# A two-layer decoder trunk on one core: the mixer's convolution on VectorE, norms by block, banks exchanged, and products on the identity matrix in the opening and the norms

## The chip, the core and the metric

The kernel runs on one of the eight cores of a Trainium2 chip. The metric is the device time of one execution in microseconds (us); of several runs the median counts. A core has five engines with queues of their own: TensorE (PE in the profile), VectorE (DVE), ScalarE (ACT), GpSimd (POOL) and SyncE (SP), which here only issues transfers. Engines meet through semaphores: `wait_ge(s, n)` holds an engine's queue until `s` has reached `n`, `then_inc` raises it when an instruction is done. `step(...)` waits for the engine's own instruction.

## What is computed

A residual stream of 256 tokens by 1024 features goes through two layers and a last RMS norm, all in float32:

```
h = RMSNorm(x); z = h @ W_in  -> [x_lru 512 | y_gate 512 | c_q 256 | c_kv 128 | k_rope 32]
group A: causal depthwise conv(4) of x_lru -> RG-LRU scan -> * gelu(y_gate)
         (gates r, i = sigmoid of a block-diagonal product of the conv's result)
group B: q = W_uq RMSNorm(c_q), [k_nope|v] = W_ukv RMSNorm(c_kv), rope, causal softmax attention, 8 heads
x += concat(A, B) @ W_out
x += FFN(RMSNorm(x)): layer 0 dense SwiGLU (2816), layer 1 top-2-of-8 expert SwiGLU (1792)
```

The convolution is `y[t] = w0*x[t-3] + w1*x[t-2] + w2*x[t-1] + w3*x[t] + b` for each of the 512 channels.

## The kernel before, in words

**Weights.** SP loads them in chunks of up to 1 MB into seven slots `raw`. ACT rounds a chunk to `w_hi` (`hi(first, c)`, L664), DVE subtracts to `w_lo` (`lo(first, c)`, L908), PE multiplies: `three` (L1277 to L1279) makes every product of three in the narrower type, low by high, high by low, high by high. `w_hi` and `w_lo` have three slots, so `hi` of a chunk waits until PE has used the chunk three before it. The mixer has twelve chunks: 0 and 1 the latent part of W_in, 2 and 3 x_lru, 4 and 5 W_uq and W_ukv, 6 and 7 y_gate, 8 to 11 W_out. The order of everything is written out by hand, engine by engine; an engine runs its own list strictly in order.

**Opening.** SP loads x in two blocks of 128 tokens, the first chunk, then nine parameter vectors as rows of one tile. PE waits for all nine (`rows_in`), turns them (L1368), DVE copies them to `params` (L928) and only then scales the two blocks (L914).

**Norm.** `norm` has four stations for each block b: ACT sums squares (L670), POOL makes rstd (L590, L591), DVE scales (L914), PE turns eight tiles of 128 columns by a product with the identity (`norm_turn`, L1362). Then, a pair of tiles at a time, ACT writes `act_hi` (L680) and DVE `act_lo` (L921), and PE may multiply. There are four of them and a last one: k = 0 (opening), 1 (before the dense FFN), 2 (before layer 1), 3 (before the experts). Before k = 1, 2, 3 DVE adds the product sums of both blocks to the stream (L1106, L1119), behind `lo` of the first two chunks of the next stage. `first_block_summed` says that block 0's sums are complete, `used` that block 1's are.

**Mixer.** After the latent products DVE copies q, k, v out of the banks and applies rope. ACT copies x_lru to `xl` (L723); POOL makes the convolution of it: sixteen tensor_scalar (L614, L616), then three additions of 1024 columns (L618 to L620), which raise `conv_done`. The attention loop has a pass for each head, with these steps in different passes at a time: PE turns q and k (L1460, L1462), DVE copies them (L1032), PE scores (L1471, L1472), DVE mask and maximum (L1040), ACT exponentials (L788), PE turns the probabilities (L1481), ACT copies them (L797), PE values (L1488 to L1490). In passes 0 and 1 PE also does chunk 7; in passes 2 to 5 it does a gate product (L1451), all four in bank 5, each waiting until ACT has read the one before (L749). ACT further has the decays (L761, L766), the tanh of gelu (L776), and hi(9), hi(10). POOL does the rest of gelu and the gated input. After pass 8 the heads are split (`o_split`, L801, L1058) and the output product begins (L1277).

**Experts.** From 467 us on, PE runs the experts' products, to the end.

## Time and profile before

| | |
|---|---|
| timed runs, median of 3 | 983.63 us (981.81 to 985.16) |
| profiled execution, its own time / its span | 987.18 us / 985.4 us |
| busy: PE, PEld, DVE, ACT, POOL | 903.9 (92%), 778.0, 714.3 (72%), 593.9, 99.3 us |
| chain that ended last | PE 84%, POOL 6%, DVE 4%, ACT 4% |
| a split: L664 ACT and L908 DVE, 2048 columns | 1.9 and 2.28 us (means) |
| DMA | 237.35 MB, mean 241 GB/s |

PE is the engine that does the arithmetic; PEld is its loading of weights, which overlaps. The page's slices of the span (24.6 us each) show where PE is idle: in tenths

```profile
PE   4966979999999896776999999999999999999995
PEclk9989989999999798895999999999999999999998
```

The first slices are opening, layer 0's mixer and its norm; slices 14 to 19 are the norm before layer 1, layer 1's mixer and the routing. PEclk is the clock that TensorE was granted; a dip stands behind idle time.

### The profile page before, as it was taken

Reading aid. Unit: us, or ns where it says so; the run is one execution under the profiler, and the core shown is the slowest. Engines: PE = TensorE matmul, PEld = TensorE weight load, DVE = VectorE, ACT = ScalarE, POOL = GpSimd, SP = SyncE. Lnnn points to the kernel's source line nnn. Section 1 sums busy time; section 2 is a strip of 40 time slices with the busy share of each in tenths; the row PEclk is TensorE's granted clock in tenths of the full one; section 3 lists DMA queues with packets and bytes.
Section 4 is the critical chain, followed back from the end, with each engine's and each line's share of the span. In section 5 each row is a group of like instructions: output and inputs, shape, how many; then the busy total and the mean of one; then the engine's idle time right before and its main releaser. Section 6 shows DMA issues by size and latency. Waiting matters only on the chain.

```text
span 985.4 us, 14084 instructions
## 1 busy us (share of the span) xinstructions
PE 903.9 (92%) x4961; PEld 778.0 (79%) x4961; DVE 714.3 (72%) x851; ACT 593.9 (60%) x686; POOL 99.3 (10%) x118
## 2 busy tenths in 40 slices
PE   4966979999999896776999999999999999999995
PEld 4965779999998795664888888888888888888884
DVE  4644555445445464366899999999999999999985
ACT  6536443433443445535677777787777767777773
POOL 1483000000000176210000000000000000000000
PEclk9989989999999798895999999999999999999998
DMA  9503635565553441232699999999999999999971
GB/s 319 202 1 121 231 128 173 179 206 172 191 178 103 165 164 52 85 117 71 207 360 353 353 352 340 355 346 343 353 344 349 355 337 352 341 350 356 345 247 43
DMA packets 174210, 237.35 MB, mean 241 GB/s; under 512 B 9830, under 2 KB 149196, under 8 KB 174172
## 3 DMA queue, kind: packets, MB, share of 16 engines
q1 hardware_dynamic: 173996, 236.27, 70.6%
q0 software_dynamic: 176, 0.56, 0.2%
q8 instruction: 25, 0.41, 0.2%
q14 instruction: 13, 0.11, 0.0%
HBM read 235.75 MB, written 1.05 MB: 240 GB/s over the span
## 4 chain that ended last, share of the span: by engine, by line
PE 84%; POOL 6%; DVE 4%; ACT 4%; issue 1%; SPq 0%; DMA 0%; POOLq 0%; ACTq 0%; DVEq 0%
PE bank L1277 25%; PE bank L1279 25%; PE bank L1278 25%; PE bank L1605 2%; PE bank L1340 1%; PE bank L1451 1%; POOL ta L616 1%; POOL ts L616 1%; DVE w_lo L908 1%; POOL xc L620 1%; ACT pr L788 1%; POOL gg L616 1%; ACT w_hi L664 1%; PE bank L1616 1%; PE bank L1617 1%
## 5 line engine op out<-in xcount | busy, mean ns | idle before, releaser
L908 DVE TENSOR_TENSOR w_lo<-raw,w_hi 128x2048 fp32r<-128x2048 f32 (+2 forms) x225 | 511.6, 2280 | 145.2 <-ACT w_hi L664 144.8
L664 ACT ACTIVATE w_hi<-raw 128x2048 fp32r<-128x2048 f32 (+2 forms) x225 | 426.7, 1901 | 155.9 <-PE bank L1279 153.2
L1277 PE MATMUL bank<-w_hi,act_lo 128*128 128x512 f32 (+1 forms) x544 | 215.7, 397 | 12.3 <-DVE act_lo L1058 7.5
L1279 PE MATMUL bank<-w_hi,act_hi 128*128 128x512 f32 (+1 forms) x544 | 213.7, 393 | 0.0
L1278 PE MATMUL bank<-w_lo,act_hi 128*128 128x512 f32 (+1 forms) x544 | 213.6, 393 | 0.0
L1277 PE MATMUL bank<-act_hi,w_lo 128*128 128x256 f32 x480 | 136.6, 285 | 0.7 <-DVE act_lo L921 0.7
L1277 PE MATMUL bank<-w_hi,sm_lo 128*128 128x512 f32 (+1 forms) x336 | 135.8, 404 | 0.7 <-DVE w_lo L908 0.7
L1278 PE MATMUL bank<-act_lo,w_hi 128*128 128x256 f32 x480 | 135.8, 283 | 0.0
L1279 PE MATMUL bank<-act_hi,w_hi 128*128 128x256 f32 x480 | 135.8, 283 | 0.0
L1277 PEld LDWEIGHTS bank<-w_hi,act_lo 128*128 128x128 f32 x544 | 104.2, 192 | 35.9 <-issue 11.9
L1279 PE MATMUL bank<-w_hi,sm_hi 128*128 128x512 f32 (+1 forms) x336 | 130.8, 389 | 0.0
L1278 PE MATMUL bank<-w_lo,sm_hi 128*128 128x512 f32 (+1 forms) x336 | 130.0, 387 | 0.0
L1279 PEld LDWEIGHTS bank<-w_hi,act_hi 128*128 128x128 f32 x544 | 104.2, 191 | 20.7
L1278 PEld LDWEIGHTS bank<-w_lo,act_hi 128*128 128x128 f32 x544 | 104.3, 192 | 19.8
L1277 PEld LDWEIGHTS bank<-act_hi,w_lo 128*128 128x128 f32 x480 | 92.0, 192 | 2.0 <-issue 1.0
L1278 PEld LDWEIGHTS bank<-act_lo,w_hi 128*128 128x128 f32 x480 | 92.0, 192 | 0.5
L1279 PEld LDWEIGHTS bank<-act_hi,w_hi 128*128 128x128 f32 x480 | 92.0, 192 | 0.0
L590 POOL TENSOR_SCALAR mean<-ssq 128x1 f32<-128x1 f32 x10 | 3.2, 325 | 775.7 <-ACT xn L670 775.7
L1277 PEld LDWEIGHTS bank<-w_hi,sm_lo 128*128 128x128 f32 x336 | 63.6, 189 | 13.5 <-issue 2.1
L1279 PEld LDWEIGHTS bank<-w_hi,sm_hi 128*128 128x128 f32 x336 | 63.0, 188 | 13.8
L1278 PEld LDWEIGHTS bank<-w_lo,sm_hi 128*128 128x128 f32 x336 | 63.4, 189 | 10.8
L484 ACT ACTIVATE sm_hi<-bank 128x256 fp32r<-128x256 f32 x56 | 21.6, 386 | 52.9 <-PE bank L1340 52.9
...
## 6 DMA issues: line engine op xcount, KB each, us to landing
...
```

The source lines that it names most:

```text
L484: act.activation(sm_hi[:, s % SLOTS, 0, :], bank[6 + s % 2][:, 0:FW], ACT.Copy).then_inc(hidden_hi_made, 1)
L616: ins = pool.tensor_scalar(tap[:, t, :], src, params[:, w:w + 1], None, ALU.mult)
L620: pool.tensor_tensor(xc[:], xc[:], gg[:], ALU.add).then_inc(conv_done, 1)
L664: act.activation(w_hi[:, split_slot(first, c), 0:width], raw[:, raw_slot(first, c), 0:width], ACT.Copy).then_inc(hi_made, 1)
L788: ins = act.activation(pr[:, h % 2, c0:c1], pr[:, h % 2, c0:c1], ACT.Exp, scale=-1.0, bias=nmx[:, h % 2, j:j + 1], accum_out=rs[:, j, h:h ...
L908: dve.tensor_tensor(w_lo[:, s, 0:width], raw[:, raw_slot(first, c), 0:width], w_hi[:, s, 0:width].bitcast(F32), ALU.subtract).then_inc(lo_ ...
L1277: pe.matmul(o, a_l, b_h, start=start, stop=False, **k)
L1278: pe.matmul(o, a_h, b_l, start=False, stop=False, **k)
L1279: return pe.matmul(o, a_h, b_h, start=False, stop=stop, **k)
L1340: ins = pe.transpose(bank[6 + s % 2][:, j * P:(j + 1) * P], h[:, j, :], ident[:])
L1451: ins = pe.matmul(bank[5][:, (t % 2) * SEQ:(t % 2 + 1) * SEQ], gate_bd[:, w, t, :], xc[:, t, :], start=True, stop=True)
L1605: ins = pe.matmul(bank[kt // 4][:, (kt % 4) * P:(kt % 4 + 1) * P], xg[k][:, b, f], s[:, b, :], start=(k == 0 and b == 0 and kt % 4 == 0), ...
```

## The change

1. Opening: ACT issues five of the nine parameter rows ahead of its own work, SP the other four behind the first chunk, which comes in three transfers; its first half is split on its own. DVE scales both blocks first and copies the parameters after. PE makes six products `ident` by `ident` first (`keep_busy`), turns block 0, then the parameters, then block 1. The angles are computed behind split 2; split 1 stands in the middle of `norm_split`.
2. The convolution leaves POOL: DVE makes tap 3 when `xl` is there, taps 2 and 1 in pass 0 of the attention loop, tap 0 in pass 1, one tensor_scalar and three scalar_tensor_tensor for each tile of 256 columns.
3. Gate products of tiles 2 and 3 go to bank 7 instead of bank 5 and wait for no reading of the ones in bank 5. hi(10) moves from pass 6 to 8, lo(8) and lo(9) move one pass later, lo(10) behind the first product of the gated input.
4. Norms 1, 2 and 3: DVE adds and scales block 0 before it adds block 1; lo of the next stage's second chunk stands behind the second addition. For this `norm_turn` and the sums of the stage before use different banks: layer 1's mixer has all its banks exchanged (`layer_banks`), as has the dense FFN, and `NORM_BANK` says where a norm turns to.
5. Norms 1, 2 and 3: PE makes twelve products `ident` by `ident` between the turning of the two blocks. Their result is overwritten.

PE's order in the opening; `xn` is the scaled stream, `yg` holds the rows. Before:

```order
L1368 MATMUL bank<-ident,yg 128x102
L1362 MATMUL bank<-ident,xn 128x128 x16
L1277 MATMUL bank<-w_hi,act_lo 128x416
L1278 MATMUL bank<-w_lo,act_hi 128x416
L1279 MATMUL bank<-w_hi,act_hi 128x416
```

Now:

```order
L1403 MATMUL bank<-ident 128x128 x6
L1412 MATMUL bank<-ident,xn 128x128 x8
L1417 MATMUL bank<-ident,yg 128x102
L1412 MATMUL bank<-ident,xn 128x128 x8
L1320 MATMUL bank<-w_hi,act_lo 128x416
```

The turning of the parameters has moved from the head of the list between the two blocks, and six products stand ahead.

DVE's order from split 7 into pass 2 of the attention loop (`qkT` the copy for the scores, `pr,nmx` mask and maximum, `xc` the convolution). Before:

```order
L908 TENSOR_TENSOR w_lo<-raw,w_hi 128x2048
L1032 COPY qkT<-bank 96x512 x2
L1040 ISA pr,nmx<-bank,mask 128x128
L1040 ISA nmx 128x1
L1040 ISA pr,nmx<-bank,mask 128x256
L1040 ISA nmx 128x1
L1032 COPY qkT<-bank 96x512
```

Now:

```order
L918 TENSOR_TENSOR w_lo<-raw,w_hi 128x2048
L1073 COPY qkT<-bank 96x512
L1034 SCALAR_TENSOR_TENSOR xc<-xl,params,xc 128x256 x8
L1073 COPY qkT<-bank 96x512
L1081 ISA pr,nmx<-bank,mask 128x128
L1081 ISA nmx 128x1
L1081 ISA pr,nmx<-bank,mask 128x256
L1081 ISA nmx 128x1
L1034 SCALAR_TENSOR_TENSOR xc<-xl,params,xc 128x256 x4
L1073 COPY qkT<-bank 96x512
```

Twelve instructions of the convolution stand between the copies; the first four are ahead of split 6.

DVE's order in the norm before the dense FFN (`xs` the stream). Before:

```order
L1095 TENSOR_TENSOR act_lo<-ts,act_hi 128x512
L908 TENSOR_TENSOR w_lo<-raw,w_hi 128x2048 x2
L1106 TENSOR_TENSOR xs<-xs,bank 128x512 x4
L914 TENSOR_SCALAR xn<-xs,rstd 128x1024 x2
L921 SCALAR_TENSOR_TENSOR act_lo<-bank,params,act_hi 128x256 x8
```

Now:

```order
L918 TENSOR_TENSOR w_lo<-raw,w_hi 128x2048
L927 TENSOR_TENSOR xs<-xs,bank 128x512 x2
L923 TENSOR_SCALAR xn<-xs,rstd 128x1024
L927 TENSOR_TENSOR xs<-xs,bank 128x512 x2
L918 TENSOR_TENSOR w_lo<-raw,w_hi 128x2048
L923 TENSOR_SCALAR xn<-xs,rstd 128x1024
L937 SCALAR_TENSOR_TENSOR act_lo<-bank,params,act_hi 128x256 x8
```

The scaling of block 0 has moved ahead of the addition of block 1, and one of the two splits behind it.

```diff
+        def load_rows(eng, first, last):
+
+            r0 = 0
...
+                if first <= i < last:
+                    eng.dma_start(rows[r0:r0 + v.shape[0], :], v).then_inc(rows_in, 16)
+                r0 += v.shape[0]
...
-                dve.tensor_tensor(two(hid), two(sg), bank[5 + 2 * (s % 2)][:], ALU.mult).then_inc(hidden_ready, 1)
+                dve.tensor_tensor(two(hid), two(sg), bank[1 + 2 * (s % 2)][:], ALU.mult).then_inc(hidden_ready, 1)
...
             return finish, turned
+
+        NORM_BANK = (4, 4, 0, 0)
+
+        def layer_banks(l):
+
+            return [bank[i ^ (4 * l)] for i in range(8)]
...
+            _, k, src = next(iter(mix_sources(0)))
+            dst = raw[:, 0, 0:k * ZT].rearrange("p (k n) -> p k n", k=k)
+            sp.dma_start(dst[:, 0:2, :], src[:, 0:2, :]).then_inc(first_half_in, 16)
+            for k in (2, 3):
+                sp.dma_start(dst[:, k:k + 1, :], src[:, k:k + 1, :]).then_inc(landed[0], 16)
+            load_rows(sp, 5, 9)
...
-                pool.wait_ge(conv_input_copied, l + 1)
-                for j, tap in enumerate((ta, gg, ts, xc)):
-                    for t in range(LT):
-                        w = 32 + (l * CONV_W + j) * LT + t
-                        cb = 64 + l * LT + t
-                        src = xl[:, t, j:j + SEQ]
-                        if j == CONV_W - 1:
-                            ins = pool.tensor_scalar(tap[:, t, :], src, params[:, w:w + 1], params[:, cb:cb + 1], ALU.mult, ALU.add)
-                        else:
-                            ins = pool.tensor_scalar(tap[:, t, :], src, params[:, w:w + 1], None, ALU.mult)
-                step(ins)
-                pool.tensor_tensor(xc[:], xc[:], ts[:], ALU.add)
-                step(pool.tensor_tensor(gg[:], gg[:], ta[:], ALU.add))
-                pool.tensor_tensor(xc[:], xc[:], gg[:], ALU.add).then_inc(conv_done, 1)
-
...
             step = stepper(act, a_ch)
...
                 else:
-                    norm(0, lambda b: (x_in[b], 16))
-                    hi(first, 0, 4 * ZT)
+                    for b in range(NB):
+                        act.wait_ge(x_in[b], 16)
+                        square(b)
...
                     act.wait_ge(params_ready, 1)
-                norm_split(2 * l, l * KT)
+                norm_split(2 * l, l * KT, None if l else lambda: hi(first, 1, 4 * ZT))
+                hi(first, 2)
                 if l == 0:
-                    hi(first, 1, 4 * ZT)
 
                     act.activation(lru_c[:, 0, :], params[:, 88:96], ACT.Exp, scale=-1.0).then_inc(softplus_steps, 1)
                     act.wait_ge(softplus_steps, 1)
...
-                    dve.wait_ge(rstd_ready, NB * k + b + 1)
-                    dve.tensor_scalar(xn[:, b, :], xs[:, b, :], rstd[:, b:b + 1], None, ALU.mult).then_inc(block_normed, 1)
-
-            def norm_split(k, gain0):
+            def norm(k, b):
+                dve.wait_ge(rstd_ready, NB * k + b + 1)
+                dve.tensor_scalar(xn[:, b, :], xs[:, b, :], rstd[:, b:b + 1], None, ALU.mult).then_inc(block_normed, 1)
+
+            def add_sums(banks, b, added):
+                for j in range(2):
+                    ins = dve.tensor_tensor(xs[:, b, 512 * j:512 * j + 512], xs[:, b, 512 * j:512 * j + 512], banks[2 * b + j][:], ALU.add)
+                ins.then_inc(added, 1)
...
-
+                    for b in range(NB):
+                        norm(0, b)
+                    dve.wait_ge(params_turned, 1)
+                    dve.tensor_copy(params[:], bank[0][:, 0:102]).then_inc(params_ready, 1)
+                if l == 0:
+
+                    dve.wait_ge(first_half_hi_made, 1)
+                    dve.tensor_tensor(w_lo[:, 0, 0:2 * ZT], raw[:, 0, 0:2 * ZT], w_hi[:, 0, 0:2 * ZT].bitcast(F32),
+                                      ALU.subtract).then_inc(first_half_lo_made, 1)
+                    dve.wait_ge(hi_made, 1)
+                    dve.tensor_tensor(w_lo[:, 0, 2 * ZT:4 * ZT], raw[:, 0, 2 * ZT:4 * ZT], w_hi[:, 0, 2 * ZT:4 * ZT].bitcast(F32),
+                                      ALU.subtract).then_inc(lo_made, 1)
+                norm_split(2 * l, l * KT, None if l else lambda: lo(first, 1, 4 * ZT))
...
+
+                def conv(j):
+
+                    for t in range(LT):
+                        w = 32 + (l * CONV_W + j) * LT + t
+                        src = xl[:, t, j:j + SEQ]
+                        if j == CONV_W - 1:
+                            cb = 64 + l * LT + t
+                            ins = dve.tensor_scalar(xc[:, t, :], src, params[:, w:w + 1], params[:, cb:cb + 1], ALU.mult, ALU.add)
+                        else:
+                            ins = dve.scalar_tensor_tensor(out=xc[:, t, :], in0=src, scalar=params[:, w:w + 1], in1=xc[:, t, :],
+                                                           op0=ALU.mult, op1=ALU.add)
+                    if j:
+                        step(ins)
+                    else:
+                        ins.then_inc(conv_done, 1)
+
+                dve.wait_ge(conv_input_copied, l + 1)
+                conv(3)
                 lo(first, 6)
 
                 dve.wait_ge(used, first + 5)
                 for j in range(2):
                     ins = dve.tensor_copy(qcat[:, 0, 4 * j:4 * j + 4, :],
...
+                    if i == 0:
+                        conv(2)
+                        conv(1)
+                    if i == 1:
+                        conv(0)
+                    if i == 3:
                         lo(first, 8)
-                    if i == 4:
+                    if i == 5:
...
-                lo(first, 10)
...
+                lo(first, 10)
...
                 lo(f0, 0)
+                dve.wait_ge(first_block_summed, 2 * l + 1)
+                add_sums(bk, 0, mixer_added)
+                norm(2 * l + 1, 0)
+                dve.wait_ge(used, first + MIX_CHUNKS)
+                add_sums(bk, 1, mixer_added)
                 lo(f0, 1)
-                dve.wait_ge(first_block_summed, 2 * l + 1)
-                for b in range(NB):
-                    if b:
-                        dve.wait_ge(used, first + MIX_CHUNKS)
-                    for j in range(2):
-                        ins = dve.tensor_tensor(xs[:, b, 512 * j:512 * j + 512], xs[:, b, 512 * j:512 * j + 512], bank[2 * b + j][:], ALU.add)
-                    ins.then_inc(mixer_added, 1)
-                norm(2 * l + 1)
+                norm(2 * l + 1, 1)
...
+                    dve.wait_ge(first_block_summed, 2)
+                    add_sums(bank[4:], 0, dense_added)
+                    norm(2, 0)
+                    dve.wait_ge(used, FIRST["mix", 1])
+                    add_sums(bank[4:], 1, dense_added)
                     lo(FIRST["mix", 1], 1, 4 * ZT)
-                    dve.wait_ge(first_block_summed, 2)
-                    for b in range(NB):
...
+                    norm(2, 1)
...
+            def keep_busy(o, n):
+
+                for _ in range(n):
+                    pe.matmul(o, ident[:], ident[:], start=True, stop=True)
+
             def norm_turn(k):
                 for b in range(NB):
+                    if b and k:
+                        keep_busy(bank[NORM_BANK[k] + KT // 2 - 1][:, SEQ + P:2 * SEQ], 12)
                     pe.wait_ge(block_normed, NB * k + b + 1)
                     for kt in range(KT):
                         c = (kt % 2) * SEQ + b * P
-                        ins = pe.transpose(bank[4 - 4 * (k % 2) + kt // 2][:, c:c + P], xn[:, b, kt * P:(kt + 1) * P], ident[:])
+                        ins = pe.transpose(bank[NORM_BANK[k] + kt // 2][:, c:c + P], xn[:, b, kt * P:(kt + 1) * P], ident[:])
                         if b and kt % 2:
                             ins.then_inc(input_turned, 1)
+                    if b == 0 and k == 0:
+                        pe.wait_ge(rows_in, 16 * 9)
+                        pe.transpose(bank[0][:, 0:102], rows, ident[0:102, 0:102]).then_inc(params_turned, 1)
 
             pe.wait_ge(constants_made, 1)
-            pe.wait_ge(rows_in, 16 * 9)
-            pe.transpose(bank[0][:, 0:102], rows, ident[0:102, 0:102]).then_inc(params_turned, 1)
-            pe.wait_ge(params_ready, 1)
+            keep_busy(bank[1][:, 0:P], 6)
 
             for l in range(DEPTH):
                 first = FIRST["mix", l]
+                bk = layer_banks(l)
                 norm_turn(2 * l)
+                if l == 0:
+                    pe.wait_ge(params_ready, 1)
...
@@ -1445,10 +1505,10 @@
 
                 def gate_product(w, k):
 
-                    if w or k:
-                        pe.wait_ge(gates_read, 4 * l + 2 * w + k)
+                    if w:
+                        pe.wait_ge(gates_read, 4 * l + k + 1)
                     for t in (2 * k, 2 * k + 1):
-                        ins = pe.matmul(bank[5][:, (t % 2) * SEQ:(t % 2 + 1) * SEQ], gate_bd[:, w, t, :],
+                        ins = pe.matmul(bk[5 + 2 * k][:, (t % 2) * SEQ:(t % 2 + 1) * SEQ], gate_bd[:, w, t, :],
                                         xc[:, t, :], start=True, stop=True)
                     ins.then_inc(gates_summed, 1)
 
...
-                    if i == 2:
-                        pe.wait_ge(conv_done, l + 1)
-                        pe.wait_ge(gate_weights_in, 64 * (l + 1))
                     if 2 <= i <= N_HEADS + 1:
                         p_turn(i - 2)
                     if i == 3:
                         pe.wait_ge(gate_branch_copied, l + 1)
+                    if i == 7:
+                        pe.wait_ge(gates_read, 4 * l + 4)
                     if i >= 3:
                         values(i - 3)
+                    if i == 2:
```

## Rows read from the trace of the kernel before

**Rows 1.** Windows, the expert stage: busy time of PE, PEld, DVE, ACT, POOL; clock, DMA share, GB/s.

```profile
480.00:960.00 480.00, 480.00 (x2326) 394.42 (x2325) 446.01 (x423) 359.83 (x346) 0.00 (x0) 1.00 1.01 344
```

**Rows 2.** Waits of PE: engine, tile, line, waited for; us in total, times, longest.

```profile
PE bank L1362 <- DVE xn L914: 15.5, 5, 5.8
```

**Rows 3.** Timeline of PE, norm before layer 1: start, us, line, operation [idle before, releaser].

```profile
320.92 0.39 PE L1279 MATMUL bank<-w_hi,sm_hi 128*128 128x512 f32 x1
...
328.19 0.69 PE L1277 MATMUL bank<-w_hi,act_lo 128*128 128x416 f32 x1 [0.65 <-DVE act_lo L921]
...
334.22 0.37 PE L1279 MATMUL bank<-w_hi,act_hi 128*128 128x416 f32 x1
...
334.80 0.35 PE L1279 MATMUL bank<-w_hi,act_hi 128*128 128x416 f32 x1
334.99 0.35 PE L1277 MATMUL bank<-w_hi,act_lo 128*128 128x416 f32 x1
```

**Rows 4.** Timeline of the opening, ACT, POOL and PE.

```profile
5.38 1.06 ACT L670 ACTIVATE xn<-xs 128x1024 f32<-128x1024 f32 x1 [0.23 <-DMA xs<-in_x]
...
6.89 0.55 POOL L591 TENSOR_TENSOR rstd<-mean,mhalf 128x1 f32<-128x1 f32 x1
...
9.70 0.40 PE L1368 MATMUL bank<-ident,yg 102*128 102x102 f32 x1 [9.70 <-DMA yg<-in_kv_norm]
...
16.50 0.69 PE L1277 MATMUL bank<-w_hi,act_lo 128*128 128x416 f32 x1 [1.65 <-DVE act_lo L921]
```

**Rows 5.** Timeline of DVE, norm before the experts.

```profile
446.64 2.35 DVE L1127 TENSOR_TENSOR left<-xn,xg 128x1024 f32<-128x1024 f32 x2
448.92 3.21 DVE L921 SCALAR_TENSOR_TENSOR act_lo<-bank,params,act_hi 128x256 fp32r<-128x256 f32 x8
454.63 0.41 DVE L1130 COPY lgT<-bank 8x256 f32<-8x256 f32 x1 [2.50 <-PE bank L1279]
```

**Rows 6.** Timeline of DVE and ACT, layer 0's attention.

```profile
56.37 0.69 DVE L1032 COPY qkT<-bank 96x512 f32<-96x512 f32 x1 [2.87 <-PE bank L1462]
...
60.34 0.69 DVE L1032 COPY qkT<-bank 96x512 f32<-96x512 f32 x1 [2.67 <-PE bank L1462]
...
61.56 3.69 DVE L908 TENSOR_TENSOR w_lo<-raw,w_hi 128x2048 fp32r<-128x2048 f32 x1
...
78.89 0.40 ACT L788 ACTIVATE pr<-pr,nmx 128x128 f32<-128x128 f32 x1 [4.18 <-DVE nmx L1040]
...
79.78 0.81 ACT L749 ACTIVATE ta<-bank,lru_c 128x256 f32<-128x256 f32 x2
...
80.86 1.09 ACT L761 ACTIVATE tr<-ta,lru_c 128x256 f32<-128x256 f32 x2
...
99.12 1.22 DVE L1077 SCALAR_TENSOR_TENSOR tb<-ta,tb 128x1020 f32<-128x1020 f32 x1
```

**Rows 7.** Timeline of PE: ends of POOL's waits, first output products, both layers.

```profile
67.50 0.90 PE L1481 MATMUL bank<-ident,pr 128*128 128x128 f32 x3 [6.54 <-POOL xc L620]
...
97.16 0.47 PE L1277 MATMUL bank<-w_hi,act_lo 128*128 128x512 f32 x1 [2.18 <-DVE act_lo L1058]
...
380.24 0.90 PE L1481 MATMUL bank<-ident,pr 128*128 128x128 f32 x3 [6.54 <-POOL xc L620]
...
411.77 0.47 PE L1277 MATMUL bank<-w_hi,act_lo 128*128 128x512 f32 x1 [2.17 <-DVE act_lo L1058]
...
416.18 0.49 PE L1481 MATMUL bank<-ident,pr 128*128 128x128 f32 x3
```

**Rows 8.** Timeline of PE and DVE, norm before the dense FFN.

```profile
122.79 0.39 PE L1279 MATMUL bank<-w_hi,act_hi 128*128 128x512 f32 x1
...
124.72 2.47 DVE L1106 TENSOR_TENSOR xs<-xs,bank 128x512 f32<-128x512 f32 x4
...
129.61 0.75 DVE L914 TENSOR_SCALAR xn<-xs,rstd 128x1024 f32<-128x1024 f32 x1 [0.72 <-POOL rstd L591]
...
133.28 0.36 PE L1277 MATMUL bank<-act_hi,w_lo 128*128 128x256 f32 x1 [0.65 <-DVE act_lo L921]
```

175 lines of the change are left out of this document (89 added, 86 removed).

## The prediction

> **What bounds the kernel now.** I read the page's shares first: TensorE (PE) is busy 92% of the span and holds 84% of the chain that ended last. The stretches then show where that share is made: from 480 to 960 us PE has no idle time at the full clock, with DMA at 344 GB/s [rows 1]. That is half the run, the change does not touch it, and it moves forward or back as a whole with whatever comes before it. What can be won is the idle time of PE in the first 480 us. The waits of PE name it: 15.5 us for the normed blocks (L914, three norms and the opening) [rows 2], 9.7 for the last row of parameters [rows 4], and 6.5 in each layer for the convolution that POOL computes (L620) [rows 7]. To it comes what TensorE's clock costs after such a wait: 18 products of 416 columns took from 328.19 to 334.22, 0.335 us each (1.2 GHz), and then 0.19 (2.4 GHz) [rows 3].
>
> All sums below are made in the profiled execution, 987.2 us for a span of 985.4; the median of the three timed runs is 983.6, and I carry the difference of 3.6 to the end.
>
> **Opening.** Before, PE does nothing until all nine rows of parameters are in at 9.70; VectorE's (DVE) first act is to copy them, so both normed blocks wait too, though the second rstd stands at 7.44 [rows 4]. ACT splits the first chunk only when all of it has landed, too. First product: 16.50 [rows 4]. After: block 0 is normed from about 6.3, block 1 from 7.7 (0.1 to 0.3 later than the rstd of before, as ACT issues five rows ahead of its first square: five at SP's 0.3 to 0.5 us are some 2 us, and x lands only at 4.0). PE: eight transposes at 0.22 (3.65 us for 16 in the opening) 7.1 to 8.9, the parameters at about 9.3, eight more to 11.1. DVE then has both halves of the split (1.9 us together, page: 2.28 for 2048 columns) from 9.6 to 11.5, and one act_lo pair, 0.8 (3.21 for eight) [rows 5]. First product about 12.4: **4.1 us** earlier. The six products on the identity are ahead of it: one such f32 product of 128 columns has the two passes of the scores' product, 0.43 us at the low level, so 2.6 us from 4.2 to 6.8, while PE would wait anyway. If they bring the clock up earlier, up to eleven products of 0.35 become 0.19, 1.7 us; if parameters or first chunk land as late as before (9.6), the start is 13.4. Bounds 3 and 6; I take 4.5.
>
> **Convolution and attention.** POOL's 27 us of taps go. DVE has one tensor_scalar and three scalar_tensor_tensor for each of four tiles. The nearest row is act_lo, 0.40 us for 256 columns out of PSUM [rows 5]; from below, 1020 columns in 1.22 us make 0.31 for 256 [rows 6]. The first tap (four, 1 to 1.6 us) falls into DVE's idle time before split 6. Taps 2 and 1 (eight, 2.5 to 3.2 us) take the 2.87 that DVE is idle before the second qkT copy, tap 0 (1.2 to 1.6) the 2.67 before the third, at 60.34 [rows 6]; PE asks for the result at 61.0 (67.50 - 6.54) [rows 7]. If this cover were gone, all 16 at 0.40 would be 6.4 us on the path. So the wait of 6.5 goes wholly, and what is late next is ACT: in a pass it does the exponentials in 0.89 us, gate and copy of pT in 1.08, and a decay (four activations) in 2.2 [rows 6]. From 61.7, where its second exponentials start (unchanged), to its half of o_split(0) stand: a copy, the gate branch and a split, 0.4 + 0.95 + 1.92; six exponentials, 5.4; four gates with copies, 4.3, and one more copy, 0.4; two decays, 4.4; gelu 1.05; and 0.7 for handing over. That is 19.5, to 81.2. lo(8) will run beside POOL's gelu, as a split did beside its convolution in 3.69 us [rows 6] instead of 2.28 (page); 1.0 of the 1.4 reaches ACT. o_split on ACT and DVE (1.3) ends at 83.6, and the first product of the output matrix starts there instead of at 97.16 [rows 7]: **13.4 us** in layer 0. PE has 2.06 us of work in a pass and 1.0 for a gate product, so it is not the bound; that the gate products get a second bank takes away its waits of 1.5 us for ACT. hi(10), moved behind the exponentials of head 7, is ready when asked for.
> Layer 1 has the same order but took longer: from the end of POOL's wait (67.50 and 380.24) to that product it is 29.66 us against 31.53, and twelve products behind it took 4.4 us, where 0.23 each would make 2.7, through low clock [rows 7]. Half of these 3.5 I count as gained, as the chain is ACT's, whose instructions don't care for PE's clock: **15.1 us**. Bounds for both layers together: 20 (the two waits of 6.5, the gates, the low clock that follows the waits) and 34.
>
> **Norm before the dense FFN.** T, the last output product's end, is 123.2; before, split 1 of the next stage stands ahead of all additions, and the first product comes at 133.28, T + 10.1 [rows 8]. After: block 0 is added and normed before T. Block 1: additions 1.24 (2.47 for four), square to rstd 2.06 [rows 4, 8], and in this time the moved split, 2.29, so the norm starts at T + 3.65 and ends at T + 4.35. From the second norm's end to the product it took 2.9 with transposes at the low level; at the high one 2.5. T + 6.9: **-3.2 us**. The twelve identity products are 2.6 us at 0.22 between block 0's transposes and T + 3.7, hidden; at the low level they are 5.1 and end at T + 6.2, which costs 1.8 in each norm.
>
> **Norm before layer 1.** Here only one chunk lies behind first_block_summed: T is 321.3, block 0's additions begin at T - 2.7, and its norm, for which DVE waits in order, ends at T + 1.35. Only then block 1 is added: 1.24 + 2.06 + 0.7 gives T + 5.4, and the product T + 7.9, where it was T + 6.9 [rows 3]. That part costs 1.0. If the clock stays up, 18 products fall from 0.335 to 0.19, 2.8 us [rows 3]. **-1.8 us**.
>
> **Norm before the experts.** T is 439.4. Logits are copied at 454.63, T + 15.2 [rows 5]. After: second norm ends T + 4.35, ACT's f16 copy 1.1, the second subtraction 1.15, eight act_lo 3.2 [rows 5], the last pair's products 0.8: T + 10.8. **-4.4 us**.
>
> Sum: 4.5 + 13.4 + 15.1 + 3.2 + 1.8 + 4.4 = 42.4. 987.2 - 42.4 = 944.8; less 3.6: **941 us**. Banks exchanged between products and transposes cost nothing by themselves: as many instructions, same sizes.
>
> **Rivals.**
> *The clock falls inside attention.* In layer 1 it did so at 412 to 416, behind a wait of only 2.2 us [rows 7], and in passes with waits of 1.5. Against it: in layer 0 the same waits left it up. If it falls in both layers as in layer 1, gate products and passes of 4.1 + 2.0 us put PE level with ACT: 3 us lost in each, and the identity products in one norm outlast their shadow (1.8): 949.
> In the Trainium skill, "TensorE: Matmul & The Clock Gate", section "A second HAM failure mode: psum-queue depth-cycling", short idles between groups of matmuls can be enough to make the clock swing, not one long idle alone. By that rule this rival is the likelier one, since ACT leaves PE a short idle in each pass; layer 1 agrees with it, layer 0 does not.
>
> *DVE becomes the bound in attention.* It gets 5 to 6 us more and its splits run beside POOL. At 0.40 for each tap and 3.69 for two splits, exponentials come 1.5 us later in two passes of each layer: 6 us less gained, 947.
>
> *The rework gains only its visible waits* (two of 6.5, opening 3, norms 4, that is 20): then ACT's chain is longer than I add it up. 964. Against it: its instructions are the same, and it idles 4.2 us before a single one of the exponentials [rows 6].
>
> *Slower than before.* The long stage needs 344 GB/s at a DMA share of 1.01 [rows 1]. If starting 42 us earlier with fewer chunks in store made it DMA-bound, it would have to lose more than the gain: 42 in 505 us, from the point at which the chunks arrive at less than 317 GB/s. 20 GB/s below that (297) the stage takes 585 us, 80 more: 1021. Against it: no wait of PE there is for a landing, and seven slots are filled during the mixer either way.
>
> **Numbers.** Forecast 0.47 (935 to 947), clock 0.22, DVE 0.13, waits only 0.13, slower 0.03, and 0.02 that it nets nothing. The likeliest is 941. Range 932 to 958: below it, the clock up in the opening and all 3.5 us of layer 1. This kernel's measurement tells 0.3%, 3 us, from no change. Faster 0.95, within 0.3% 0.02, slower 0.03.
>
> **What would show it.** First product near 12.4; no wait of PE for the convolution; first output product 13 to 14 us sooner after the q and kv products; ACT busy nearly throughout from then on; the span from last output product to first dense product 6.9, before layer 1 7.9, and there 416-column products at 0.19 from the first one on; PE's waits for L914 down from 15.5 to about 8. Wrong would be: a wait of the gate products for DVE, identity products at 0.43 inside a norm, a stage behind 480 us that is longer than before.

## The result, and the profile after the change

The changed kernel takes **945.75 us** (median of 4 runs, 942.61 to 947.16); the kernel before, on the same chip, 984.39 (981.81 to 985.85). The ratio is 0.9606, with a 95% interval of 0.9574 to 0.9638: 38.6 us less. Forecast were 941 us, within 932 to 958. The profiled run took 947.16 us for a span of 945.1; before it was 987.2 for 985.4.

I compare the spans in eight stretches, each cut at a product of PE whose start both traces show. From the page of the changed kernel, busy times and chain:

```profile
PE 898.0 (95%) x5045; PEld 776.3 (82%) x5045; DVE 723.3 (77%) x884; ACT 593.3 (63%) x687; POOL 52.9 (6%) x80
...
PE 89%; DVE 4%; ACT 4%; issue 1%; POOL 1%; ACTq 0%; POOLq 0%; DVEq 0%
```

And its timeline of PE, the products at which the stretches begin (start, us, engine, line, tiles; in brackets the idle time before it):

```profile
12.44 0.64 PE L1320 MATMUL bank<-w_hi,act_lo 128*128 128x416 f32 x1 [2.23 <-DVE act_lo L937]
77.75 0.47 PE L1320 MATMUL bank<-w_hi,act_lo 128*128 128x512 f32 x1 [1.39 <-DVE act_lo L1099]
87.21 0.47 PE L1320 MATMUL bank<-w_hi,act_lo 128*128 128x512 f32 x1 [1.57 <-DVE act_lo L1099]
111.24 0.35 PE L1320 MATMUL bank<-act_hi,w_lo 128*128 128x256 f32 x1 [1.28 <-DVE act_lo L937]
309.14 0.43 PE L1320 MATMUL bank<-w_hi,act_lo 128*128 128x416 f32 x1 [1.28 <-DVE act_lo L937]
374.42 0.47 PE L1320 MATMUL bank<-w_hi,act_lo 128*128 128x512 f32 x1 [1.38 <-DVE act_lo L1099]
408.80 0.37 PE L1320 MATMUL bank<-act_hi,sm_lo 128*8 128x256 f32 x1 [2.19 <-DVE act_lo L937]
426.21 0.77 PE L1320 MATMUL bank<-w_hi,act_lo 128*128 128x512 f32 x1 [2.49 <-DVE act_lo L1230]
```

The starts of before are in [rows 3, 4, 7, 8], and from the same timeline 106.58 and 422.80 (second chunk of the output product), 449.93 (router), 467.68 (experts). The second chunk of layer 1 is at 383.86 after. So:

| stretch | before | after | change | forecast |
|---|---|---|---|---|
| to the first product | 16.50 | 12.44 | -4.1 | -4.5 |
| layer 0's mixer, to the second output chunk | 90.08 | 74.77 | -15.3 | -13.4 |
| rest of the output product, norm before the FFN | 26.70 | 24.03 | -2.7 | -3.2 |
| dense FFN and norm before layer 1 | 194.91 | 197.90 | +3.0 | +1.0 |
| layer 1's mixer, to the second output chunk | 94.61 | 74.72 | -19.9 | -15.1 - 2.8 |
| rest of the output product, norm before the router | 27.13 | 24.94 | -2.2 | -4.4 |
| router, places, gather | 17.75 | 17.41 | -0.3 | 0 |
| experts to the end | 517.7 | 518.9 | +1.2 | 0 |

The eight make 40.3 us, the difference of the spans. The mixers gave more than forecast, the norms much less, and two stretches became longer: the experts, forecast as unchanged, and the dense FFN with the norm behind it, by 3.0 instead of 1.0. The forecast of 4.4 for the last norm is counted to the copy of the logits, which lies in the router's stretch; to that copy the gain is 2.5 us.

**Attention.** The wait of 6.54 us for the convolution [rows 7] is gone. VectorE (DVE) does the taps where they were put, and ACT's waits in the passes are down from 8.9 us before exponentials and 5.8 before a copy to this (waits of ACT from 57 to 77 us: what waits, for whom, us in total, times, longest):

```profile
ACT pr L795 <- DVE nmx L1081: 1.3, 2, 1.0
ACT pT L804 <- ACT tb L756: 0.2, 1, 0.2
```

Timelines of DVE, POOL and ACT in layer 0, taps, gelu and the two ends of ACT's chain:

```profile
49.19 3.37 DVE L1034 SCALAR_TENSOR_TENSOR xc<-xl,params,xc 128x256 f32<-128x256 f32 x8
...
57.20 0.40 ACT L795 ACTIVATE pr<-pr,nmx 128x128 f32<-128x128 f32 x1 [1.00 <-DVE nmx L1081]
...
59.37 2.29 DVE L918 TENSOR_TENSOR w_lo<-raw,w_hi 128x2048 fp32r<-128x2048 f32 x1
...
59.60 3.80 POOL L626 TENSOR_TENSOR gg<-yg 128x1024 f32<-128x1024 f32 x1 [27.43 <-ACT yg L788]
...
76.30 0.57 ACT L808 ACTIVATE act_hi<-bank 128x512 fp32r<-128x512 f32 x1
```

From the second exponentials to o_split it is 19.1 us, where I had added up 19.5. The eight taps took 0.42 us each.

**The norms.** Ahead of the dense FFN, POOL, DVE and PE:

```profile
104.52 2.84 PE L1403 MATMUL bank<-ident 128*128 128x128 f32 x24
...
105.06 2.29 DVE L918 TENSOR_TENSOR w_lo<-raw,w_hi 128x2048 fp32r<-128x2048 f32 x1
...
106.41 0.98 POOL L608 TENSOR_SCALAR mean<-ssq 128x1 f32<-128x1 f32 x1 [4.62 <-ACT xn L672]
...
108.06 0.75 DVE L923 TENSOR_SCALAR xn<-xs,rstd 128x1024 f32<-128x1024 f32 x1 [0.72 <-POOL rstd L609]
...
108.87 1.09 PE L1412 MATMUL bank<-ident,xn 128*128 128x128 f32 x8 [1.50 <-DVE xn L923]
```

The mean of one column took 0.98 us; in the norm before layer 1, for block 0 with DVE idle, it took 0.19 (at 300.64). It ends at 107.39, just behind the moved split (107.35). The second norm follows 0.8 us late. The twelve identity products (24 records, two passes each) ran at 0.22 us, in the shadow, as forecast. But the clock fell behind them all the same, at the first products of the FFN (windows; busy times of PE, PEld, DVE, ACT, POOL, then the granted clock):

```profile
110.00:112.00 2.00, 0.76 (x4) 0.79 (x5) 1.78 (x5) 2.00 (x7) 0.00 (x0) 0.87 1.01 354
112.00:114.00 2.00, 2.00 (x12) 2.00 (x11) 1.45 (x4) 2.00 (x3) 0.00 (x0) 0.50 0.01 3
```

From 111.6 to 114.8 the products of 256 columns came at 0.213 us, 1.2 GHz, and then at 0.12. Before the change the clock fell earlier, in the long wait, and was back for these products at 133. The same happened at layer 1's first products (0.347 each from 309.7 to 312.8), and at some fourteen of the router's (0.213 each from 409.0 to 411.7).

### The profile page after: what moved, and what is told of

The parts are those of the page before. It is cut to its first block, busy times and chain, and to the rows that moved or that the text cites. A ratio compares the mean times of both kernels' runs of the same rounds, so it can differ in the third digit from the quotient of the medians.

```text
span 945.1 us, 14251 instructions
## 1 busy us (share of the span) xinstructions
PE 898.0 (95%) x5045; PEld 776.3 (82%) x5045; DVE 723.3 (77%) x884; ACT 593.3 (63%) x687; POOL 52.9 (6%) x80
## 4 chain that ended last, share of the span: by engine, by line
PE 89%; DVE 4%; ACT 4%; issue 1%; POOL 1%; ACTq 0%; POOLq 0%; DVEq 0%
PE bank L1320 28%; PE bank L1322 27%; PE bank L1321 27%; PE bank L1666 2%; PE bank L1383 1%; PE bank L1677 1%; PE bank L1678 1%; ACT pr L795 1%; ACT xn L672 1%; DVE w_lo L918 1%; DVE xs L927 1%; POOL mean L608 0%; DVE xn L923 0%; ACT w_hi L668 0%; DVE act_lo L937 0%
## 5 line engine op out<-in xcount | busy, mean ns | idle before, releaser
L918 DVE TENSOR_TENSOR w_lo<-raw,w_hi 128x2048 fp32r<-128x2048 f32 (+3 forms) x224 | 507.2, 2270 | 128.2 <-ACT w_hi L668 127.8
L668 ACT ACTIVATE w_hi<-raw 128x2048 fp32r<-128x2048 f32 (+3 forms) x224 | 425.1, 1902 | 143.3 <-PE bank L1322 142.6
L1320 PEld LDWEIGHTS bank<-w_hi,act_lo 128*128 128x128 f32 x544 | 103.8, 191 | 35.1 <-issue 13.2
L1322 PEld LDWEIGHTS bank<-w_hi,act_hi 128*128 128x128 f32 x544 | 103.8, 191 | 20.6
L1321 PEld LDWEIGHTS bank<-w_lo,act_hi 128*128 128x128 f32 x544 | 103.9, 191 | 19.9
```

What stands on the lines that cost most here:

```text
L668: act.activation(w_hi[:, split_slot(first, c), 0:width], raw[:, raw_slot(first, c), 0:width], ACT.Copy).then_inc(hi_made, 1)
L918: dve.tensor_tensor(w_lo[:, s, 0:width], raw[:, raw_slot(first, c), 0:width], w_hi[:, s, 0:width].bitcast(F32), ALU.subtract).then_inc(lo_ ...
L1320: pe.matmul(o, a_l, b_h, start=start, stop=False, **k)
L1321: pe.matmul(o, a_h, b_l, start=False, stop=False, **k)
L1322: return pe.matmul(o, a_h, b_h, start=False, stop=stop, **k)
```

## Experiments

Differences are of medians, against 945.75 (changed kernel) or against the kernel before, timed again beside each run (medians 984 to 986). Their uncertainty is some 3 us, so the stretches of the traces stand beside them. The opening's new order and the exchanged banks were not taken back one by one; what is said of them rests on the trace of the changed kernel.

A stretch also holds what the clock did at its start, and that differs between traces where the program and the waits are the same. In front of the FFN the changed kernel's PE waits are 1.50 and 1.28 us, and the clock fell. The kernel with the splits at their old places (below) has the same order and the same waits there, and in its trace the clock stayed up (PE, then the window with the clock in third place from the end):

```profile
112.04 1.09 PE L1412 MATMUL bank<-ident,xn 128*128 128x128 f32 x8 [1.50 <-DVE xn L923]
114.41 0.36 PE L1320 MATMUL bank<-act_hi,w_lo 128*128 128x256 f32 x1 [1.28 <-DVE act_lo L937]
...
116.00:118.00 2.00, 2.00 (x19) 2.00 (x18) 1.24 (x3) 1.34 (x1) 0.00 (x0) 1.00 0.00 0
```

In front of layer 1, with 0.69 or 0.70 and 1.28 us, it fell in the changed kernel and in that one, and stayed up in two others (convolution back on POOL, one gate bank). At the first products of the opening it was low or high with the same order too. One such fall costs 1.2 to 2.8 us, so a stretch of one trace tells an edit's worth only to about that.

### The mixers: which edit gave the 35.2 us

Three edits meet there: the convolution on DVE, a second bank for the gates, and new places for three splits. The first two I put into the kernel before, alone and together; all three I took out of the changed kernel, one at a time.

**Convolution alone, in the kernel before.**

```diff
-                for j, tap in enumerate((ta, gg, ts, xc)):      # POOL
+                dve.wait_ge(conv_input_copied, l + 1)            # DVE, ahead of lo(first, 6)
+                conv(3)
...
+                    if i == 0:
+                        conv(2)
+                        conv(1)
+                    if i == 1:
+                        conv(0)
```

> The kernel before the change with one edit: the convolution goes from POOL to VectorE (16 instructions, three places in its order), nothing else. Kernel before: 984 us. Theory A: POOL's 27 us held up ACT's and DVE's chains in the whole attention, so most of the mixers' gain (15.2 and 18.3 us) comes from this edit alone: 20 to 28 us, 956 to 964. Rival B: it gives only the two visible waits of 6.5 us, and the rest came from the second gate bank and the moved splits: 971. Rival C: without the moved splits VectorE is late for the copies of qkT: 975.

974.31 us (ratio 0.9888, 0.9845 to 0.9931), 12.1 less. Theory A fell. By the time C is nearest (975), B is 3.3 away (971), and by the trace neither holds as it was put: DVE is not late for the copies of qkT, as it waits for PE ahead of them (11.3 us in six waits from 50 to 85), and the mixers lose more than the two visible waits. In the trace, whose run was the fastest of four (971.54 us), the two mixers are 17.1 us shorter (85.66 and 81.94 to the second chunk), the first product comes 1.0 later, and the FFN's stretch is 2.1 longer. Some 2.8 us of the 17.1 are the clock: layer 1's first products ran at 0.19 here and at 0.347 in the kernel before, and the FFN's first ones the other way round. In layer 0 ACT still waits for the masked maximum, 7.4 us in four waits.

**Second gate bank alone, in the kernel before.** In that kernel the gate products waited for ACT's reading in six visible waits, 8.8 us in both layers:

```profile
PE bank L1451 <- ACT ta L749: 5.7, 4, 1.5
PE bank L1451 <- ACT tb L749: 3.1, 2, 1.5
```

```diff
-                    if w or k:
-                        pe.wait_ge(gates_read, 4 * l + 2 * w + k)
+                    if w:
+                        pe.wait_ge(gates_read, 4 * l + k + 1)
...
-                        ins = pe.matmul(bank[5][:, ...
+                        ins = pe.matmul(bank[5 + 2 * k][:, ...
```

> The kernel before the change (984 us) with one edit: the gate products of tiles 2 and 3 have a bank of their own, so that PE waits for ACT's reading only from the third product on. In the changed kernel taking this away cost 12.4 us. Theory A: it is worth the same here, since PE's order and ACT's are the same, and three waits of 1.5 us in each layer go, with what follows them: 972 to 975. Rival B: it pays only where VectorE does the convolution, since otherwise the third pass starts late for POOL and ACT has spare time behind it: 981 to 984.

973.26 us (0.9868, 0.9847 to 0.9889), 12.6 less: theory A. The mixers are 15.0 us shorter, with POOL's wait of 6.5 us still in place.

**Both, in the kernel before.**

> The kernel before the change with two edits: the convolution on VectorE (alone: 974.3 us) and the second gate bank. Theory A: parts of the mixers' gain add up, as they do when each is taken out of the changed kernel (13.3 for the convolution, 12.4 for the bank, 7.7 for the splits' places, together 33.4, and the mixers gained 33.5): 961 to 963, and what is missing to the changed kernel is 7.7 for the splits and 8 for opening and norms. Rival B: without the moved splits VectorE holds up ACT in the same passes, and the bank brings 6 or less: 968 or more.

960.0 us (0.9747, 0.9725 to 0.9769), 25.9 less, where the two alone make 24.7. By the times they add up: theory A (the time is 1 us below its 961 to 963). By the stretches there is less, 28.6 us where the two alone make 32.1, and the clock's share in the three traces differs by about that. The 6.6 that are missing to 35.2 are then the splits', with the same uncertainty.

**Convolution back on POOL, in the changed kernel.**

```diff
-                dve.wait_ge(conv_input_copied, l + 1)
-                conv(3)
...
+                for j, tap in enumerate((ta, gg, ts, xc)):      # on POOL, as before
+                pool.wait_ge(conv_done, l + 1)                   # ahead of gelu, which shares gg
```

> The changed kernel (945.75 us) with the convolution back on POOL, all else as changed (two gate banks, splits at their new places). With the convolution as the only edit, the kernel before became only some 12 us faster (974.3 beside 986.4), and the two mixers 15.7 us of the 33.5 that the whole change takes from them. Theory A: the convolution and the other edits in the mixers add up, each worth about half: this kernel loses 13 to 17 us, 960 to 963. Rival B: the edits need each other, since with the convolution late everything behind the gates is late too: most of the 33.5 us goes, 973 to 979. Rival C: only the visible waits of 6.5 us come back: 958 to 959.

959.0 us (0.973, 0.9695 to 0.9764), 13.3 more. By the time C is nearest and B is excluded; A, from 960, is within the uncertainty. PE's wait for POOL in layer 0 is only 4.3 us here, and that mixer is 6.7 longer (both together 11.8), so the visible wait alone doesn't make it.

**One gate bank, in the changed kernel.**

```diff
-                    if w:
-                        pe.wait_ge(gates_read, 4 * l + k + 1)
+                    if w or k:
+                        pe.wait_ge(gates_read, 4 * l + 2 * w + k)
```

> The changed kernel with the four gate products of a layer in one bank again, each behind the wait until ACT has read the one before. Theory A: the prediction's, that ACT is the bound in attention and the second bank brings nothing of its own: 945 to 947. Rival B: the wait sits in PE's order ahead of the next head's products, so the next exponentials come late and ACT idles; with the convolution alone moved, ACT had idle times of 2.6, 2.1 and 1.7 us before exponentials: 4 to 6 us in each layer, 954 to 958.

958.16 us (0.9723, 0.969 to 0.9756), 12.4 more; the mixers are 13.4 us longer. Theory A, the prediction's, falls; B has the mechanism, at the upper end of its range. Timelines of PE and ACT of this kernel:

```profile
63.22 1.13 PE L1511 MATMUL bank<-xc,gate_bd 128*128 128x256 f32 x4 [2.51 <-ACT ta L756]
...
66.84 0.40 ACT L795 ACTIVATE pr<-pr,nmx 128x128 f32<-128x128 f32 x1 [3.30 <-DVE nmx L1081]
...
72.91 0.40 ACT L795 ACTIVATE pr<-pr,nmx 128x128 f32<-128x128 f32 x1 [1.88 <-DVE nmx L1081]
...
79.28 0.40 ACT L795 ACTIVATE pr<-pr,nmx 128x128 f32<-128x128 f32 x1 [3.34 <-DVE nmx L1081]
```

PE waits 2.5 us until ACT has read a gate. Behind that wait, in PE's order, stand the transposes and scores of the next head; DVE's masked maximum waits for them, and ACT for DVE. A circle through three engines closes once a pass, and ACT idles 3.3, 1.9 and 3.3 us. The second bank cuts it.

**Splits at their old places, in the changed kernel.**

```diff
-                    if i == 3:
+                    if i == 2:
                         lo(first, 8)
-                    if i == 5:
+                    if i == 4:
                         lo(first, 9)
...
-                    if i == N_HEADS:
+                    if i == 6:                                   # ACT
                         hi(first, 10)
```

> The changed kernel with the splits of three weight chunks at the places of before: VectorE's of chunks 8 and 9 one pass earlier, ACT's of chunk 10 in pass 6 instead of 8, VectorE's of chunk 10 ahead of the first recurrence product. Theory A: VectorE has no room for a split of 2.29 us in the passes that now hold the convolution; it makes a masked maximum late, and ACT idles 2.6 us there as it did with the convolution alone moved; ACT's split in pass 6 (1.9 us) costs its own length: 3 to 5 us in each layer, 952 to 956. Rival B: ACT's chain has the same instructions in either order and VectorE the time for them: within 1 us of 945.75.

953.49 us (0.9672, 0.9646 to 0.9698), 7.7 more; the mixers are 7.9 longer. Theory A by size, but not all of its mechanism. DVE and POOL in this kernel:

```profile
62.01 2.36 POOL L628 TENSOR_TENSOR gg<-gg,yg 128x1024 f32<-128x1024 f32 x1
...
62.37 4.15 DVE L918 TENSOR_TENSOR w_lo<-raw,w_hi 128x2048 fp32r<-128x2048 f32 x1
```

Here the second split, chunk 9's, starts 0.36 us behind an operation of POOL and takes 4.15 instead of 2.29; ACT's next exponentials wait 1.0 us. In the changed kernel the split started first, and POOL's product of yg took 3.80; here, with DVE's split elsewhere, the same product takes 1.89. Nobody waits for POOL there. A further part of the 4 us in each layer is the clock: PE waits 2.18 us for the first output product instead of 1.39, and seven products of the output matrix in layer 0 and eight in layer 1 took 0.43 instead of 0.23, some 1.5 us. The rest, ACT's own split of 1.9 us ahead of the last exponentials among it, I did not take apart.

### The norms

**Norms in the order of before, in the changed kernel** (both splits, both additions, both norms; identity products kept).

```diff
-                norm(2 * l + 1, 0)
                 dve.wait_ge(used, first + MIX_CHUNKS)
                 add_sums(bk, 1, mixer_added)
-                lo(f0, 1)
+                norm(2 * l + 1, 0)
                 norm(2 * l + 1, 1)
```

> The changed kernel with the order of work in the three norms as before (both splits first, both blocks added, then both normed), the products on the identity kept. Theory A: the new order of each norm is worth what the traces show between T (last product of the stage) and the first product: 2.7 us ahead of the dense FFN, minus 1.5 ahead of layer 1, 2.5 ahead of the experts, so 3.7 in all: 949.5. Rival B: as block 1's long split (2.29 us) leaves the stretch between its addition and its rstd, POOL's mean takes 0.19 again and VectorE is free when rstd is there, so nearly nothing is lost: 946 to 947. Rival C: block 0's transposes come 3 us later and the identity products with them, so that PE's products outlast block 1's norm: over 951.

953.98 us (0.9674, 0.9654 to 0.9694), 8.2 more: rival C. The stretch to the FFN is 30.57 us instead of 24.03, the one to the router 30.12 instead of 24.94, and some 4.9 of these 11.7 us come back elsewhere, most of it with the clock: in this trace layer 1's mixer is 1.6 shorter, the router 1.5 and the experts 1.1, as fewer or none of their first products were slow. PE of this kernel:

```profile
109.09 1.97 PE L1414 MATMUL bank<-ident,xn 128*128 128x128 f32 x8 [5.75 <-DVE xn L925]
110.85 4.31 PE L1405 MATMUL bank<-ident 128*128 128x128 f32 x24
115.00 1.04 PE L1414 MATMUL bank<-ident,xn 128*128 128x128 f32 x8
```

After 5.75 us idle the clock is low, and the identity products come when block 1 is already normed (at 110.5): 4.31 us for nothing. So 8.2 us is the price of the old order with these products in it, not of the old order alone; the kernel before had 26.70 here.

**Second split behind the norm, in the changed kernel.**

```diff
                 add_sums(bk, 1, mixer_added)
-                lo(f0, 1)
                 norm(2 * l + 1, 1)
                 if l == 0:
-                    norm_split(1, 16)
+                    norm_split(1, 16, lambda: lo(f0, 1))
```

(The same before layer 1; for the experts it stands behind the eight act_lo.)

> The changed kernel with the second split of the next stage's weights taken from in front of block 1's normalization and put between the second and third pair of the act_lo splits (for the experts: behind all eight). Theory A: POOL's mean took 0.98 us instead of 0.19 because VectorE's split of 2.29 us ran beside it, and VectorE itself ended it 0.4 to 0.7 us before the rstd was there, so the norm before the dense FFN and the one before the experts each gain 0.8 us and the one before layer 1 about 0.8 too: 2.4 us, 943.4. Rival B: POOL's mean is long for another reason (its first instruction after a long idle): it stays 0.98 and the time is 945 to 946. Rival C: the later splits make the next chunk late: a wait of PE for w_lo of 1 us or more appears, 947.

940.81 us (0.9542, 0.951 to 0.9573), 4.9 less. Its POOL and PE:

```profile
105.34 0.19 POOL L608 TENSOR_SCALAR mean<-ssq 128x1 f32<-128x1 f32 x1 [4.62 <-ACT xn L672]
...
107.01 1.09 PE L1411 MATMUL bank<-ident,xn 128*128 128x128 f32 x8 [0.71 <-DVE xn L923]
```

Theory A in its mechanism: the mean is back at 0.19, and the stretches to the FFN and to the router are each 0.8 us shorter (23.25, 24.16), the one with the norm before layer 1 0.4. That is 2.0 us, near the 2.4 it forecast, and not the 4.9. Another 1.5 us stands in layer 1's mixer, whose first products ran at the full clock, and 1.1 ahead of the second output chunk of layer 0, where this edit changes nothing and the opening's products ran at the full clock. In front of layer 1 the idle time before block 1's transposes went from 0.69 to 0.30 us; but the clock stayed up in two runs with 0.69 or 0.70 as well, so it isn't shown that the edit did it.

### The clock

**No identity products at all, in the changed kernel** (both calls of keep_busy removed).

> The changed kernel without any product on the identity that is thrown away (6 in the opening, 12 in each of the three norms). It ran at 945.75 us. Theory A: they hold TensorE's clock up only part of the way, as it falls at 111.5, 309.5 and 409 although they ran; without them it falls earlier, block 1's transposes take 1.9 us instead of 1.1 and the low stretch still lies partly over the first products: 1 us lost in each norm, and some 0.5 in the opening where the stretch at the low level starts later: 949. Rival B: the low stretch has a length of its own (3.4 us each of the three times), and if it begins earlier it also ends earlier, before the products: then the dense products start at the full clock, as they did before the change at 133, and the kernel is 1 to 3 us faster: 943. Rival C: they bring nothing, 945 to 946.5.

947.61 us (0.9613, 0.9581 to 0.9644); by the ratio no difference, by the spans 0.3 us longer. The median lies between rival C (945 to 946.5) and theory A (949); by the ratio it is C. Its PE:

```profile
109.01 1.97 PE L1410 MATMUL bank<-ident,xn 128*128 128x128 f32 x8 [4.18 <-DVE xn L923]
111.63 0.55 PE L1320 MATMUL bank<-act_hi,w_lo 128*128 128x256 f32 x1 [0.65 <-DVE act_lo L937]
```

Block 1's transposes are slow now, 1.97 us instead of 1.09, of which 0.25 reaches the FFN's first product; and its products are slow until 114.6, as they are with the identity products. These thirty-six and six products bring nothing that can be measured, in this number and place.

**More of them, in the changed kernel**: 18, 14 and 18 between the blocks, 6 ahead of block 0 before layer 1, and 8, 5, 5 and 9 behind block 1's transposes.

```diff
+                keep_busy(bank[(2, 3, 7, 4)[k]][:, 0:P], (8, 5, 5, 9)[k])
```

> The changed kernel with more thrown-away products: 18, 14 and 18 instead of 12 between the blocks of the three norms, 6 ahead of block 0 in the norm before layer 1, and behind block 1's transposes 8 in the opening and 5, 5 and 9 in the norms, so that TensorE has hardly an idle us between the last product of one stage and the first of the next. Theory A: the clock falls after idle time, and what idle is left in the norms (1.5 and 1.3 us) is what brings it down at the first products; filled, it stays up: 17 dense products at 0.12 instead of 0.213 (1.6 us), 10 of layer 1 at 0.19 instead of 0.347 (1.5), 15 of the router at 0.115 instead of 0.213 (1.4), 9 in the opening at 0.19 instead of 0.347 (1.4): up to 5.9 us, 940. Rival B: the clock falls in these places whatever TensorE does: then products at the low level outlast their shadow, 0.4 us each: 947 to 950.

941.05 us (0.9548, 0.9516 to 0.958), 4.7 less; span 5.9 less. Theory A (940). Its windows:

```profile
110.00:112.00 2.00, 1.84 (x16) 1.68 (x15) 2.00 (x6) 2.00 (x7) 0.00 (x0) 1.00 0.79 279
112.00:114.00 2.00, 2.00 (x19) 2.00 (x18) 1.24 (x5) 1.94 (x2) 0.00 (x0) 1.00 0.00 0
```

With waits of 0.16 us left where there were 1.50 and 1.28, the clock stays at 2.4 GHz through all three norms: 1.5 us less in the FFN's stretch, 1.5 in layer 1's mixer, 1.5 in the router's. So the loss was no fixed price of the norms. One trace could be chance, but the two kernels below fill the same gaps, and there too the clock stayed up at all three places: nine of nine. With the gaps (changed kernel, one gate bank, convolution on POOL, splits at their old places, second split behind) it fell at eleven of fifteen.

### Both, and a version faster than either

**Combined**: the two edits above (14, 12 and 14 between the blocks) and identity products in the router's waits, 8, 7 and 9.

> The changed kernel with the two edits that made it faster, taken together (the second split behind block 1's normalization: 940.8; more products on the identity: 941.05; with 14, 12 and 14 between the blocks now), and thrown-away products in the router's waits too: 8 ahead of the places, 7 ahead of the gather, 9 ahead of the first expert's product. Theory A: the two gains of 4.7 to 4.9 us are of different kinds in two thirds (POOL's mean and VectorE's order 3.7 us; clock 4.5 us) and the rest overlaps: 937.5; the router's part keeps the clock up from 412 to 432, where gather and first expert products run at half the clock: 16 products of f16 at 0.1 and 12 at 0.43 instead of 0.23, 3 to 5 us more: 933 to 935. Rival B: the clock falls in the router all the same, and the added products, at 0.43 us each, outlast the waits of VectorE: 1.3, 1.2 and 1.4 us lost, 941.

936.48 us (0.9499, 0.9473 to 0.9525), between theory A (933 to 935) and rival B (941). The clock is up at the first expert product (it was 0.50 from 420 to 432 us in the changed kernel), 3 us less to the end. But at one place the clock fell all the same, as rival B had it. PE:

```profile
408.28 0.28 PE L1644 MATMUL bank<-ident,lgT 8*128 8x8 f32 x2 [1.66 <-DVE lgT L1172]
408.50 3.51 PE L1402 MATMUL bank<-ident 128*128 128x128 f32 x16
```

The split behind the act_lo delays the copy of the logits by 1.15 us, the clock falls, and eight products of 0.43 outlast the wait of 2.1.

**Half splits**: the experts' split in halves of 1024 columns, one between block 1's addition and its rstd, one behind the act_lo; two more identity products ahead of the logits' transposes.

```diff
                 add_sums(bk, 1, mixer_added)
+                if l:
+                    half_lo(0)
                 norm(2 * l + 1, 1)
...
             norm_split(3, 24)
-            lo(EXPERT0, 1)
+            half_lo(1)
```

> The combined kernel (936.48 us) with two edits in the norm before the experts: VectorE's split of the experts' second chunk is cut into halves, one of 1.15 us between block 1's addition and its rstd and one behind the eight act_lo; and two more thrown-away products ahead of the logits' transposes. Theory A: in the combined kernel the whole split (2.29 us) behind the act_lo delayed the copy of the logits (PE waited 1.66 us for it instead of 0.51), and the clock fell in it, so that the 8 thrown-away products behind took 3.5 us and outlasted their wait of 2.1: with the halves 1.15 us and 1.4 us come back: 934. Rival B: the first half makes POOL's mean long again (0.98 instead of 0.19): 935.3. Rival C: the clock falls there all the same: 935.5.

**935.57 us** (0.9487, 0.9468 to 0.9507), the fastest. DVE, POOL and PE:

```profile
397.69 1.22 DVE L927 TENSOR_TENSOR w_lo<-raw,w_hi 128x1024 fp32r<-128x1024 f32 x1
...
399.05 0.19 POOL L608 TENSOR_SCALAR mean<-ssq 128x1 f32<-128x1 f32 x1 [4.59 <-ACT xn L672]
...
407.94 2.05 PE L1414 MATMUL bank<-ident 128*128 128x128 f32 x16
```

The half split is over 0.14 us before the mean begins, the eight products take 2.05 us, and from router to experts it is 13.65 us instead of 15.95. Theory A (934) has the mechanism, and the time is at rivals B and C (935.3 and 935.5), whose mechanisms the trace excludes: the mean took 0.19, and the products did not outlast their wait. Of these 2.3 us 0.9 arrive in the time. In the profiled run the first product came 1.0 us earlier than in the combined kernel, and layer 0's mixer took 1.5 us more, with a PE wait of 1.8 (0.6 there) for DVE's rotary part; the edit doesn't touch either, and why they moved stays open. (The second split behind the norm and the splits at their old places had their first product at 12.08 and 11.79, with the changed kernel's opening.)

## Why the prediction came out as it did

**Opening, 4.5: held.** 4.1; the first product at 12.44 is what I had worked out, while 11.79 to 12.82 came out in other traces of the same opening, so the agreement to 0.1 us is partly luck. The products behind it were at 0.347 until 15.65 and then at 0.19: the six products on the identity had brought the clock up by 9.2 (block 1's transposes took 1.04), and it was low again behind the 2.23 us of idle time that follow. Without these products (none at all) block 1's transposes took 1.91. With eight more behind block 1's transposes the first product takes 0.42 us instead of 0.64, and the clock is 1.00 behind it. But two kernels without the eight had that too, with idle times of 2.18 and 1.90 us, so that the eight are needed isn't shown.

**Attention, 13.4 and 15.1: ACT's chain held, the attribution did not.** ACT is the bound, as said, 19.1 us against 19.5. (The sum as written ends at 83.5, 13.6 us ahead of 97.16 and not 13.4.) The step that failed in layer 0 is "lo(8) will run beside POOL's gelu, as a split did beside its convolution in 3.69 us": it began first and took 2.29, and POOL waited. That is 1.0 of the 1.9 us; 0.4 is ACT's chain, and 0.4 came ahead of it, as the second exponentials began 4.5 us earlier where the opening had given 4.1. In layer 1 the step is "half of these 3.5 I count as gained": all low clock went.
What I priced at nothing beside it, the second gate bank and the places of the splits, is worth 13 to 15 us and 6.6 to 7.9 us of the mixers' 35.2. My sum for ACT's chain was right only because all three edits are in it; that the wait for the convolution is the large term, and that the second bank takes away no more than PE's waits, was wrong. One edit of the three leaves ACT idle in another place.

**Norm before the dense FFN, 3.2: 2.7.** T (103.8) to the product is 7.4 instead of 6.9. The failed step is "in this time the moved split, 2.29, so the norm starts at T + 3.65": I read off that VectorE was free, not what its split does to POOL (0.8 us). In the Trainium skill, "SBUF — State Buffer", section "SBUF: two separate sides", DVE with two SBUF inputs and a GpSimd op that reads SBUF hold one pair of ports by an exclusive lock, and the one that comes second is fully blocked. The three cases here agree: 0.98 us for the mean, ended with the split; 3.80 for POOL's product; 4.15 for the split when POOL was first.

**Norm before layer 1, 1.8 gained: 0.3 lost.** The chain lost 1.5 where I said 1.0 (the mean again, 0.58 instead of 0.19). "If the clock stays up" is the step that failed: some ten products instead of seventeen were slow, so 1.2 of the 2.8 us came.
And the FFN's first products, which were at the full clock before, became slow: 1.5 us that stand in no term. In the sum I let the clock only gain.

**Norm before the experts, 4.4: 2.5.** The copy of the logits comes at T + 12.7 and not T + 10.8. Again 0.8 for the mean, and 1.35 because the copy waits 2.15 us behind the last act_lo and not 0.8: the router's products run at 0.213 us. (The terms as written make T + 10.6.) The two steps that failed in the norms before it, once more.

**Expert stage, unchanged: 1.2 us longer.** The prediction had named a longer stage as a sign of being wrong. No wait of it grew. Its first products began at the low level in both kernels; the clock came back some 3 us after the first of them before (467.68, back at about 470.6), and some 6 us after it now (426.21, back at about 432.3): seven more products at 0.43 us instead of 0.23. The stage was no slower in its long part, at a DMA share of 1.03: the rival of the DMA-bound stage did not come.

**The rival "the clock falls inside attention"** is false where it was put: PE's clock is 1.00 in every window from 57 to 87 and from 350 to 385, with waits of up to 1.4 us in the passes. It is true in the norms, where it was not put. The rule that it rested on, in the Trainium skill, "TensorE: Matmul & The Clock Gate", section "A second HAM failure mode: psum-queue depth-cycling", that short idles between groups are enough to make the clock swing, agrees with the norm before the FFN (no idle above 1.50 us, and the clock fell in four of five traces) and not with the passes.

**The rivals "DVE becomes the bound" (947) and "only the visible waits" (964)** did not come. A tap took 0.42 us, even more than the 0.40 of the rival, but the splits took 2.29 and not 3.69, and ACT waited 1.3 us for DVE from 57 to 77.

In all, the norms with the low clock behind them brought 3.1 us (3.4 with the part that lies in the router's stretch) where 9.4 were forecast, and 1.2 was lost in the experts' stage; the mixers, without the clock at layer 1's start, brought 34.0 where 28.5 were forecast. The time is near the forecast partly by luck, because these stand against each other.
